# A hybrid layer's front end: x and the memory also read transposed, the rms factors applied after the products

## The diff under test

The host also lays x and the memory out transposed (`xT`, `memT`). The kernel splits them, times the norm's gain, straight from SBUF, without the rms factor, and TensorE no longer transposes either. The factor is a number for each token, so it is applied where products leave PSUM: to v, mv and the gates as a scale, to the forget logits, and, laid along a row by two products with the identity (`r_rows`), to cu (squared, which covers cc) and to the conv's output. q, k, mk and xq are normalised anyway, so there only the epsilon is scaled (`qcols`). The conv's cu leaves PSUM through VectorE instead of ScalarE. The forget weights' high and low parts stand side by side (16 columns), so 8 x 2 products with all four combinations replace 8 x 3; the two halves are added when they are transposed. The order of the first loads on the queue changes.

```diff
+            xT = xT_d.rearrange("p (k s) -> p k s", k=KD)
+            for h, loaded in ((0, raw_half_loaded), (1, raw_loaded[0])):
+                ks = slice(h * KD // 2, (h + 1) * KD // 2)
+                sp.dma_start(xT_raw[:, ks], xT[:, ks]).then_inc(xT_loaded[h], 16)
+                sp.dma_start(raw[0][:, 2 * h:2 * h + 2], piece_source(0)[:, 2 * h:2 * h + 2]).then_inc(loaded, 16)
+            load_piece(1)
             for t in range(NT):
                 sp.dma_start(x1[:, t], x_d[t * P:(t + 1) * P, :]).then_inc(x_loaded[t], 16)
-            for h, loaded in ((0, raw_half_loaded), (1, raw_loaded[0])):
-                sp.dma_start(raw[0][:, 2 * h:2 * h + 2], piece_source(0)[:, 2 * h:2 * h + 2]).then_inc(loaded, 16)
+            load_piece(2)
+            sp.dma_start(memT_raw[:].rearrange("p k s -> p (k s)"), memT_d).then_inc(memT_loaded, 16)
+            load_piece(3)
             for t in range(NT):
-                sp.dma_start(mem_sb[:, t], mem_d[t * P:(t + 1) * P, :]).then_inc(mem_loaded[t], 16)
+                sp.dma_start(mem_tok[:, t], mem_d[t * P:(t + 1) * P, :]).then_inc(mem_loaded[t], 16)
...
+            # ScalarE
+            def hi_of(raw_T, hi, gains, g, done):
+                for k in (2 * g, 2 * g + 1):
+                    ins = nc.scalar.activation(hi[:, k], raw_T[:, k], ACT.Copy, scale=cols[:, gains + k:gains + k + 1])
+                ins.then_inc(done, 1)
...
                 if step == 0:
+                    act.wait_ge(cols_loaded, 16)
                     for h in range(2):
-                        split_hi(0, (h,))
-                        for j, kind, arg in jobs_at(-1)[2 * h:2 * h + 2]:
-                            finish_job(j, kind, arg)
+                        act.wait_ge(xT_loaded[h], 16)
+                        hi_of(xT_raw, hT_hi, C_G1, h * 2, hT_hi_done)
+                        split_hi(0, (0,)) if h == 0 else hi_of(xT_raw, hT_hi, C_G1, 3, hT_hi_done)
+                        hi_of(xT_raw, hT_hi, C_G1, 1, hT_hi_done) if h == 0 else split_hi(0, (1,))
...
+                if step == 0:
+                    squares_of(0, x1, x_loaded, (gate, prob))
+                if MT_STEP <= step < MT_STEP + KD // 2:
+                    act.wait_ge(memT_loaded, 16)
+                    hi_of(memT_raw, mT_hi, C_GM, step - MT_STEP, mT_hi_done)
+                if step == MT_STEP + 1:
+                    squares_of(1, mem_tok, mem_loaded, (prob, score))
...
+            # VectorE
-            for t in range(NT):
-                dve.wait_ge(rstd_ready if t else rstd_tile0, 1)
-                nc.vector.tensor_scalar(xs[:, t], x1[:, t], rstd[:, STAT[0] + t:STAT[0] + t + 1], None, ALU.mult).then_inc(xs_ready, 1)
+            def lo_of(raw_T, hi, lo, gains, g, hi_ready, done):
+                dve.wait_ge(hi_ready, g + 1)
+                for k in (2 * g, 2 * g + 1):
+                    ins = nc.vector.scalar_tensor_tensor(lo[:, k], raw_T[:, k], cols[:, gains + k:gains + k + 1],
+                                                         plain_f32(hi[:, k]), ALU.mult, ALU.subtract)
+                ins.then_inc(done, 1)
+            lo_of(xT_raw, hT_hi, hT_lo, C_G1, 0, hT_hi_done, hT_lo_done)
+            split_lo(0, (0,))
+            for g in (1, 2, 3):
+                lo_of(xT_raw, hT_hi, hT_lo, C_G1, g, hT_hi_done, hT_lo_done)
+                if g == 1:
+                    split_lo(0, (1,))
...
+                if kind == "cu":
+                        ins = nc.vector.tensor_tensor(conv_cu[:, 2 * i:2 * i + 2],
+                                                      banks[i][:].rearrange("p (c s) -> p c s", c=2),
+                                                      r_row_2[:].unsqueeze(1).to_broadcast([P, 2, SEQ]), ALU.mult)
...
+                    nc.vector.tensor_tensor(conv_out[:], conv_out[:],
+                                            r_row[:].unsqueeze(1).to_broadcast([P, KB, SEQ]),
+                                            ALU.mult).then_inc(dve_step, 1)
...
-                        nc.vector.tensor_tensor(gate[:, t], banks[t][:], bias_gate[b[1]][:, b[2] * W:(b[2] + 1) * W],
-                                                ALU.add).then_inc(gate_biased, 1)
+                        nc.vector.scalar_tensor_tensor(gate[:, t], banks[t][:], rstd[:, STAT[0] + t:STAT[0] + t + 1],
+                                                       bias_gate[b[1]][:, b[2] * W:(b[2] + 1) * W],
+                                                       ALU.mult, ALU.add).then_inc(gate_biased, 1)
...
-                if step == 0:
-                    for t in range(NT):
-                        nc.vector.tensor_scalar(xs[:, t], mem_sb[:, t], rstd[:, STAT[1] + t:STAT[1] + t + 1], None,
-                                                ALU.mult).then_inc(xs_ready, 1)
+                if MT_STEP <= step < MT_STEP + KD // 2:
+                    lo_of(memT_raw, mT_hi, mT_lo, C_GM, step - MT_STEP, mT_hi_done, mT_lo_done)
...
+            # GpSimd, rstd_of: x and mem give qcols = eps * (mean + NORM_EPS), q, k, mk, xq add it
+                if n < 2:
+                    chained(nc.gpsimd.tensor_scalar(qcols[:, 2 + NT * n:2 + NT * (n + 1)], ms[:, 0:count], QK_EPS, None,
+                                                    ALU.mult))
+                else:
+                    chained(nc.gpsimd.tensor_tensor(
+                        means, means, qcols[:, own:own + NT].unsqueeze(2).to_broadcast([P, NT, count // NT]),
+                        ALU.add))
...
+            # TensorE
-                if kind == "mT":
-                            k = 2 * arg + i
-                            ins = nc.tensor.transpose(bank[:, i * SEQ + t * P:i * SEQ + (t + 1) * P],
-                                                      xs[:, t, k * P:(k + 1) * P], ident[:])
+                if kind == "r_rows":
+                        ins = nc.tensor.matmul(bank[:, t * P:(t + 1) * P],
+                                               rstd[:, STAT[0] + t:STAT[0] + t + 1].to_broadcast([P, P]), ident[:],
+                                               start=(t == 0), stop=(t == NT - 1), skip_group_check=True)
                 elif kind == "logit_f":
-                        for c, (a, w) in enumerate(((hT_hi, wf_hi), (hT_lo, wf_hi), (hT_hi, wf_lo))):
-                            ins = nc.tensor.matmul(bank[0:FOX_H, 0:SEQ], w[:, k], a[:, k],
-                                                   start=(k == 0 and c == 0), stop=(k == KD - 1 and c == 2))
+                        for c, a in enumerate((hT_hi, hT_lo)):
+                            ins = nc.tensor.matmul(bank[0:2 * FOX_H, 0:SEQ],
+                                                   wf_parts[:, k].rearrange("p a h -> p (a h)"), a[:, k],
+                                                   start=(k == 0 and c == 0), stop=(k == KD - 1 and c == 1))
...
-            for t in range(NT):
-                pe.wait_ge(xs_ready, t + 1)
-                for g in range(4):
-                    for k in (2 * g, 2 * g + 1):
-                        ins = nc.tensor.transpose(aux[g][:, (k % 2) * SEQ + t * P:(k % 2) * SEQ + (t + 1) * P],
-                                                  xs[:, t, k * P:(k + 1) * P], ident[:])
```

More of the change, by code:

```diff
@@ L46 @@
 C_XQ, C_XK, C_FQ, C_FK, C_BF = 36, 37, 38, 39, 40
-NCOLS = 41
+NCOLS = C_BF + FOX_H
 R_NEG, R_POS, R_END = 64, 96, 104
 STAT = [0, 2, 4, 20, 36, 44, 52, 56]
+RSTD_ORDER = [0, 2, 3, 1, 4, 5]
+MT_STEP = 2
 def blocks_and_pieces():
@@ L79, in auxiliary_jobs @@
 def auxiliary_jobs():
-    jobs = [(-1, "hT", g) for g in range(4)]
-    jobs += [(0, "logit_f", 0)]
-    jobs += [(1 + g // 2, "mT", g) for g in range(4)]
+    jobs = [(0, "logit_f", 0)]
     jobs += [(2, "forgetT", 0)]
@@ L103 @@
 JOB = {(kind, arg): n for n, (_, kind, arg) in enumerate(JOBS)}
-SPLIT_JOBS = [n for n, (_, kind, _) in enumerate(JOBS) if kind in ("hT", "mT", "fox_y", "mem_y", "zT")]
+SPLIT_JOBS = [n for n, (_, kind, _) in enumerate(JOBS) if kind in ("fox_y", "mem_y", "zT")]
 SPLIT_NO = {n: i for i, n in enumerate(SPLIT_JOBS)}
@@ L206, in hybrid_block @@
         conv_u = sb("conv_u", [P, KB, SEQ + 2], F32, v)
+        r_row = sb("r_row", [P, SEQ], F32, v)
+        r_row_2 = sb("r_row_2", [P, SEQ], F32, v)
         r = in_slots(4, 5)
@@ L314, in hybrid_block @@
         x_loaded = [sem(f"x_loaded{t}") for t in range(NT)]
+        xT_loaded = [sem(f"xT_loaded{h}") for h in range(2)]
+        memT_loaded = sem("memT_loaded")
+        cols_loaded = sem("cols_loaded")
+        hT_hi_done = sem("hT_hi_done")
+        hT_lo_done = sem("hT_lo_done")
+        mT_hi_done = sem("mT_hi_done")
+        mT_lo_done = sem("mT_lo_done")
         mem_loaded = [sem(f"mem_loaded{t}") for t in range(NT)]
@@ L336, in hybrid_block @@
         squares = sem("squares")
+        forget_parts = sem("forget_parts")
         forget_neg = sem("forget_neg")
@@ L414, in block_done, with rstd_made @@
             eng.wait_ge(half_used, 2 * LAST_PIECE[b] + 2)
+        def rstd_made(eng, n):
```

(130 more changed lines are left out.)

83 lines of the change are left out of this document (35 added, 48 removed).

## The computation

```python
h = rms_norm(x, norm1_g, NORM_EPS)              # y = x * rsqrt(mean(x*x) + eps) * g
p = h @ w_in                                    # 1024 x 6664
fq, fk, fv, f_logit, cu, cc, cb, xq, g_logit = jnp.split(p, idx, axis=-1)
q = rms_norm(fq.reshape(B, S, 8, 64), fox_q_g, QK_EPS)      # k the same
log_f = jax.nn.log_sigmoid(f_logit + b_forget)
y_fox = forgetting_attention(q, k, v, log_f)
y_conv = cb * causal_short_conv(cc * cu, conv_w)
mn = rms_norm(mem, mem_norm_g, NORM_EPS)
mk, mv = jnp.split(mn @ w_mem_kv, 2, axis=-1)   # mk is normalised again, mv is not
y_mem = memory_cross_attention(xq, mk, mv)
gates = jax.nn.sigmoid(g_logit.reshape(B, S, 3, D) + b_gate)
x1 = x + jnp.sum(gates * proj, axis=2) @ w_out
out = x1 + moe(rms_norm(x1, norm2_g, NORM_EPS), ...)        # 32 experts, 4 per token
```

## The kernel as it stood

| | |
|---|---|
| time, median of 3 | 1177.59 us |
| profiled execution | 1176.49 us, span 1174.7 us |
| TensorE busy | 1125.1 us (96%) |
| VectorE, ScalarE, GpSimd busy | 389.0, 275.7, 67.4 us |
| DMA | 451.20 MB, 384 GB/s over the span |
| chain that ended last | TensorE 62%, DMA 29%, VectorE 4% |

### Profiler output for the unedited kernel

The page is one execution under the profiler, slowest core; times in us unless marked ns, Lnnn a source line. Parts: engine busy times, 40 slices in busy tenths (PEclk is TensorE's granted clock), DMA queues, the critical chain, the costliest instruction groups (busy, mean ns, idle before and its releaser), DMA issues.

```text
span 1174.7 us, 13588 instructions
## 1 busy us (share of the span) xinstructions
PE 1125.1 (96%) x5603; PEld 531.5 (45%) x5603; DVE 389.0 (33%) x719; ACT 275.7 (23%) x430; POOL 67.4 (6%) x88
## 2 busy tenths in 40 slices
PE   8999999999999999999999999999999999999987
PEld 7779988885333333333333333333333333333322
DVE  5767776663322222222222322222212121222212
ACT  6765364342111111111111111111101020111001
POOL 6423400000000000000000000000000000000000
PEclk9999999999999999999999999999999999999999
DMA  7664449987999999999999999999999999999996
GB/s 281 212 228 151 159 148 387 420 329 304 421 432 433 432 430 430 433 434 433 431 428 433 431 432 433 428 428 433 434 434 431 428 433 432 434 425 427 428 426 258
DMA packets 27395, 451.20 MB, mean 384 GB/s; under 512 B 3616, under 2 KB 3744, under 8 KB 7264
## 3 DMA queue, kind: packets, MB, share of 16 engines
q1 hardware_dynamic: 25344, 447.23, 90.4%
q10 hardware_dynamic: 2016, 3.48, 1.0%
HBM read 449.65 MB, written 1.05 MB: 384 GB/s over the span
## 4 chain that ended last, share of the span: by engine, by line
PE 62%; DMA 29%; DVE 4%; issue 1%; ACT 1%; POOL 1%; another core or an unknown queue 1%; DVEq 0%; SPq 0%; ACTq 0%; POOLq 0%
PE aux L1772 25%; DMA ring<-w_up_dram 25%; PE acc L1574 12%; PE aux L1850 11%; DMA ring<-w_down_dram 4%; PE acc L1567 3%; PE aux L1669 3%; PE acc L1755 2%; DVE w_lo L955 1%; PE aux L1679 1%; PE aux L1802 1%; PE aux L1829 1%; POOL rstd L601 1%; DVE pick_w L1237 1%
## 5 line engine op out<-in xcount | busy, mean ns | idle before, releaser
L1772 PE MATMUL aux<-ring,xgT 128*64 128x512 f32 x2048 | 462.5, 601 | 27.0 <-DMA ring<-w_up_dram 25.5
L1772 PEld LDWEIGHTS aux<-ring,xgT 128*64 128x64 f32 x2048 | 149.0, 138 | 313.4 <-issue 265.4
L1850 PE MATMUL aux<-ring,aT 128*64 128x512 f32 x992 | 225.0, 595 | 0.6 <-DMA ring<-w_down_dram 0.6
L1317 DVE TENSOR_SCALAR glu<-aux 128x512 f32<-128x512 f32 x32 | 22.1, 692 | 374.1 <-PE aux L1772 374.1
L1850 PEld LDWEIGHTS aux<-ring,aT 128*64 128x64 f32 x992 | 67.9, 136 | 114.7 <-issue 113.1
L955 DVE TENSOR_TENSOR w_lo<-raw,w_hi 128x1024 fp32r<-128x1024 f32 x80 | 100.8, 1283 | 43.7 <-ACT w_hi L716 43.1
L896 ACT ACTIVATE sig<-glu 128x512 f32<-128x512 f32 x32 | 20.2, 630 | 394.8 <-DVE glu L1317 394.8
L716 ACT ACTIVATE w_hi<-raw 128x1024 fp32r<-128x1024 f32 x80 | 83.5, 1058 | 75.8 <-PE acc L1574 46.5
L905 ACT ACTIVATE y_hi<-aux,slot_w 128x512 fp32r<-128x512 f32 x31 | 21.3, 687 | 246.7 <-PE aux L1850 246.7
L1574 PE MATMUL acc<-w_hi,hT_hi 128*128 128x512 f32 x188 | 74.7, 397 | 1.9 <-DVE hT_lo L967 1.9
L1574 PE MATMUL acc<-w_lo,hT_hi 128*128 128x512 f32 x188 | 73.2, 390 | 0.0
(11 more groups left out here) (325 smaller groups left out, 1029.6 us busy)
## 6 DMA issues: line engine op xcount, KB each, us to landing
ring<-w_up_dram SPq DMA_DIRECT2D x48, 4096.0 KB, 48.2
ring<-w_down_dram SPq DMA_DIRECT2D x24, 4096.0 KB, 45.9
ring<-w_up_dram SPq DMA_DIRECT2D x31, 2048.0 KB, 44.8
raw<-w_front_dram SPq DMA_DIRECT2D x39, 1024.0 KB, 5.1
ring<-w_down_dram SPq DMA_DIRECT2D x13, 2048.0 KB, 12.9
ring<-w_down_dram SPq DMA_DIRECT2D x12, 512.0 KB, 30.7
ring<-w_up_dram SPq DMA_DIRECT2D x2, 1024.0 KB, 4.8
bias_gate<-b_gate_dram ACTq DMA_DIRECT2D x3, 512.0 KB, 6.9
```

The source lines that it names most:

```text
L1317: nc.vector.tensor_scalar(glu[:], bank_glu[:], LIMIT, None, ALU.min).then_inc(glu_ready, 1)
L1772: ins = nc.tensor.matmul(bank[64 * half:64 * half + 64, :], xgT[:, k], w_rows[:, c0 + half * W:c0 + (half + 1) * W], start=(k == 0), stop= ...
L1850: ins = nc.tensor.matmul(bank[64 * half:64 * half + 64, :], turned[:, j, 64 * ff_half:64 * ff_half + 64], w_rows[:, half * W:(half + 1) * ...
```

## Expected

The prediction took TensorE to bound the first 60 us and summed 2.9 (start) + 1.7 (memory transposes) + 0.8 (idle) - 0.4 (row factors, small products) = 5.0 us gained, giving 1172.6 us, between 1169.8 and 1176.0 us.

## On the chip

The kernel now needs 0.58% more time.

The time after the change is 1183.26 us, median of five runs (1182.6 to 1184.28), beside 1177.59 us before. The estimated ratio is 1.0058, 95% interval 1.0048 to 1.0069 (the two medians alone give 1.0048): slower by half a per cent, where 0.4% faster was forecast. The profiled execution's span went from 1174.7 to 1181.3 us.

The account below looks back on a forecast made before the run.

Parts of the forecast that it names:

- TensorE sets the pace: First 60 us: TensorE was taken to bound the time once its first operands exist, busy 46.31 of 48.00 us from 12 us.
- the way to the other side: First 60 us: ScalarE and VectorE fall behind, TensorE waits for split weights, time ends at 1180 us; slower had chance 0.06.
- The gain at the start: Up to the second piece: first product near 8.5 us instead of 11.73, second piece about 2.9 us earlier.
- The term of the forget logits: Before the second piece: 16 products instead of 24 for the forget logits, saving 0.94 us.
- The next terms: After the second piece's 2.9 us: 1.7 us from memory transposes, 0.8 us from idle, minus 0.4 us given back.
- The memory's transposes: On TensorE: the memory's 16 transposes leave it, saving 1.7 us.
- less idle: TensorE, 12 to 60 us: about half of 1.7 us of idle should go, counted as 0.8 us.
- the small added products: On TensorE: extra small products, together with row factors, give back 0.4 us.
- The gain should reach the end whole: Expert stage: its unbroken weight stream starts earlier by the front's whole gain, 5.0 us, as the front's last products free slots.
- the sum: Total gain forecast for the kernel: 2.9 + 1.7 + 0.8 - 0.4 = 5.0 us.
- The row factors: Rms factors applied along rows: with the extra small products they were to give back 0.4 us.

## Looking back

### Why the prediction was wrong

The forecast was 1172.6 us, and the time was 1183.26 us. The main cause is an order on two other engines. TensorE's last four transposes of k go into a PSUM bank that VectorE has to empty first, by writing the cumulated forget gates to q_rows. After the change the log-sigmoid of the forget logits stands between q's norm and k's, where it stood ahead of q's, so k's norm and all that stands behind it on VectorE came too late for TensorE. TensorE reached these transposes 3.64 us earlier than before, waited 5.55 us there for that write, and then ran the first 7 of the next piece's 24 products at half clock (granted 0.50, 1.2 GHz). With the log-sigmoid taken off ScalarE the time was 1180.1 us; with only VectorE's part of it moved ahead of q's scaling, nothing left out, 1180.81 us; with one weight split moved ahead of k's scaling as well, 1178.78 us.

How the loss adds up can be read from the two profiles: the last k transposes start 1.72 us later than before, the first scores of the forgetting attention, behind the slow piece, 3.72 us, the long stretch of the gates' pieces 5.98 us (with TensorE's waits for attention probabilities at 2.4 us instead of 0.8), and the end comes 6.6 us later. Among the changed kernels the start of the piece behind the k transposes (from one profile each) and the time (the median) go together:

| kernel | piece starts, us | time, us |
|---|---|---|
| changed, 18 warming products | 58.48 | 1183.91 |
| changed | 58.31 | 1183.26 |
| changed, conv's factors left out | 58.66 | 1182.06 |
| changed, memory's squares over 64 columns | 58.38 | 1182.7 |
| changed, log-sigmoid's VectorE part earlier | 55.74 | 1180.81 |
| changed, no Exp and Ln | 55.45 | 1180.1 |
| changed, that part and one split earlier | 53.86 | 1178.78 |
| before | 56.01 | 1177.59 |

The kernel without the conv's factors stands apart, as its edit acts behind that piece. And the start of the piece is not the whole loss: with VectorE's part of the log-sigmoid earlier the piece starts 0.27 us ahead of before, and the kernel still takes 3.2 us longer.

Point by point:

- **The failed step: "TensorE sets the pace", read from its 46.31 busy us of 48 between 12 and 60 us.** A high busy share does not say that nothing else is just as late. Before the change the last k transposes already waited 0.19 us for the same write to q_rows, which ended at 55.57 us: ScalarE, VectorE and GpSimd were on time by a hair. Any lead of TensorE there had to end in that wait unless their chain also came earlier. It came later: the write ended at 57.30 us.
- **Why the write came later.** The log-sigmoid held k's squares at 43.23 us (43.44 before), although k's products ended 3.3 us earlier; with VectorE's part of it moved ahead of q's scaling the write came 2.57 us earlier, and with Exp and Ln left out 2.87 us. The 1.73 us by which the write started later than before (55.00 against 53.27 us) lie behind the squares: low parts of the memory's transposed copy now stand between k's scaling and the weight split (1.15 us), the split took 0.4 us longer, and from the squares' start to k's scaling it took 5.66 us instead of 5.29, with one GpSimd operation more for the scaled epsilon. These three are read from the traces; no run moved the memory's splits.
- **That ScalarE and VectorE fall behind in the first 60 us was named as the way to the other side, with 1180 us, and in that it is what happened**; a chance of 0.06 was far too little for it. The wait was another: TensorE waited for a PSUM bank, not for split weights. Of the work named there the conv's factors had no part, as TensorE lays them out only at 95.26 us. The memory's splits, which the kernel made before as well, had one through their new places. The largest part, the moved log-sigmoid with its 2.94 us wait of ScalarE and its 1.28 us table load, was not named.
- **The gain at the start, put at 2.9 us up to the second piece, was 1.53 us.** The first product came at 9.49 us, not 8.5: x^T landed at 4.96 us, not 4.3, and ScalarE's table load ran behind it at 5.03 us; before it had run at 2.20 us, ahead of x's arrival. The piece then took longer: the granted clock was 0.54 from 10 to 12 us, behind a 2.0 us wait. The term of the forget logits was right: 18.55 - 16.68 = 1.87 us for 16 products, 0.94 us less than the 24 took.
- **The next terms came out in sum, in part by luck, and only up to the last k transposes.** The memory's transposes, less idle and the small added products were to give 1.7 + 0.8 - 0.4 = 2.1 us; the lead grew from 1.53 to 3.64 us, by 2.11 us. The memory's transposes had taken 1.84 us, and idle fell by about 0.8 us. But adding and transposing the two halves of the forget logits took 0.98 us where their transposes had taken 0.21, about twice the loss put down, and q's transposes, now without waits between them, took 0.39 us less, which was in no term. Over the whole stretch from 12 to 60 us idle did not fall by half, it rose from 1.7 to 6.2 us.
- **"The gain should reach the end whole" held for the loss in the experts' stage.** The lag of 5.98 us at the gates' pieces (168.71 us before) is 6.6 us at the end of the span. And apart from the one without the conv's factors, the changed kernels in the table differ from the changed kernel in time by what they differ in at the piece behind the k transposes, within 0.7 us.
- **The clock was not in the sum.** The piece behind the wait took 7.04 us instead of 5.47 us in the chain, 1.6 us more; counted from its start to the first scores behind it the difference is 1.4 us (6.98 instead of 5.56 us).
- **The row factors probably cost more than the 0.4 us put down with the small products.** On VectorE the scaling of the conv's output (1.22 us) stands ahead of the first memory head's probabilities, for which TensorE waits 1.14 us; before it did not wait there. The two products that lay out the factors take 0.45 us more. With the conv's two factors left out that wait was gone and the kernel took 1182.06 us, 1.2 us less, but the intervals of the two overlap.

About the weight split that stands ahead of the write to q_rows: the low parts of one weight piece took 3.72 us while GpSimd rounded bias rows, and 2.35 us where it was idle. The trace before shows it too (3.31 us). The Trainium skill (SBUF — State Buffer, "SBUF: two separate sides") says that VectorE with two SBUF inputs and GpSimd reading SBUF share a port pair that one of them holds for a whole instruction; the slower splits agree with it. So does the table load with the Trainium skill's page ScalarE: Activation LUTs ("What ACT_TABLE_LOAD costs"), which puts the load at about 1283 ns; here it was 1.28 us. That section of the Trainium skill adds a drain of about 1380 ns to each switch of the table set; here the log-sigmoid's Ln began 1.31 us after its Exp had ended (36.77 to 38.08 us), the load included, which leaves no room for it, and the measurement decides.

Left open: with the log-sigmoid's part and the one split moved, TensorE starts the piece behind the k transposes 2.15 us earlier than before the change, yet the time is not below before. In the profiles the way from that piece to the long stretch of the gates' pieces takes 112.70 us before and 116.89 us in the repaired kernel, 4.2 us more. The half clock (1.8 us: the piece took 7.32 us to the first scores, 5.56 before) and the waits for probabilities (2.7 us in place of 0.8) are 3.7 us of it, the two products that lay out the factors 0.45 us. No run took these away together, and none moved the memory's splits, the last of which held the piece itself back by 1.23 us.

### What to carry to other kernels

Before work is taken off the busiest engine, look for its shortest waits: a wait of 0.2 us says that another engine's chain is only just on time, and a lead won upstream can turn into idle there, here with a half clock behind it. When a dependency is moved to a later step, follow it on each engine that works in order: what waits for it, and what stands behind that wait. Put each expected gain on the start of a named instruction downstream, not on the length of a wait.

### What the runs showed of the hardware

The clock did not fall after every wait. Six of the changed kernels have the same start, with idle before the first piece: in four profiles the granted clock then fell, behind 1.8 to 2.2 us of idle (in the changed kernel itself to 0.54 from 10 to 12 us, behind 2.0 us), in two it stayed at 1.00, behind 1.75 and 2.98 us. Before the change 1.87 us of idle there left it at 1.00. At the k transposes it fell in the changed kernel and in all six made from it, after waits of 3.5 to 5.6 us and also where the idle was 1.0 us, four transposes and 1.2 us.

ScalarE's first table load, 1.28 us both times, ran at 2.20 us before the change, while x was still on its way, and at 5.03 us after it, behind the arrival of x^T. There it stands with its 1.28 us in the chain to the first product; no run moved it back.
